# Final RMSNorm of all accumulator tiles during the last three experts, with the rows that these change patched

## The edit

`final_norm` is gone. Experts 13, 14 and 15 are unrolled, and a slot is one weight chunk of them (36 in all). Tile n of `acc` is loaded, normed in place and stored to `out` along the slots from 2 + 3n/2 on, the first eight once expert 12's rows are in `acc`, the rest once expert 13's are. The rows that expert 13 and then expert 14 change are patched: their rows are gathered from `acc` into one buffer `prow`, normed, and put into `out` over what the tiles stored; both patches begin after the last tile is stored. For expert 15 nothing is added into `acc`: its rows are gathered into `prow`, added as the result is weighed, and normed and put at the end. `bounds` gives rows of meta tokens an index past the end, which the put leaves out.

```diff
+LATE = 3
...
+def tile_slot(n):
+    return 2 + (3 * n) // 2
...
+    TILES = SEQ // P
+    FIRST = E - LATE
+    AHEAD = 3
+    assert tile_slot(TILES - 1) + AHEAD + 3 < LATE * NP - 4
+    BEFORE = [sum(tile_slot(n) < NP * k + 2 for n in range(TILES)) for k in range(1, LATE)]
...
+        xf = [mem.sb(f"p7_xf{b}", [P, D]) for b in range(3)]
+        fsq, fmean, frs, fexp = (mem.sb(f"p7_{x}", [P, TILES]) for x in ("fsq", "fmean", "frs", "fexp"))
+        prow = mem.sb("p7_prow", [SG, NG, D])
...
+                def load_rows(n, slot):
+                    wait(sp, s["sc"], 48 * (FIRST + (slot - 2) // NP))
+                    wait(sp, f_st[n % 3], 16 * (n // 3))
+                    sp.dma_start(xf[n % 3][:], dr["acc"][META + n * P:META + (n + 1) * P, :]).then_inc(f_ld[n % 3], 16)
+                def store_rows(n):
+                    wait(sp, s["fy"], n + 1)
+                    sp.dma_start(out[n * P:(n + 1) * P, :], xf[n % 3][:]).then_inc(f_st[n % 3], 16)
...
+                        if isinstance(e, int):
+                            slot = NP * (e - FIRST) + i
+                            for n in tiles_at(slot - AHEAD - 3):
+                                store_rows(n)
+                            for n in tiles_at(slot - AHEAD):
+                                load_rows(n, slot - AHEAD)
...
+                def row_squares(n):
+                    wait(act, f_ld[n % 3], 16 * (n // 3) + 16)
+                    wait(act, s["fsq"], n)
+                    act.activation(junk[:], xf[n % 3][:], ACT.Square, accum_out=fsq[:, n:n + 1]).then_inc(s["fsq"], 1)
+                def patch_squares(k):
+                    wait(act, s["pld"], 48 * (k + 1))
+                    wait(act, s["fcst"], 4)
+                    for g, (_, n) in enumerate(groups):
+                        wait(act, s["fsq"], TILES)
+                        wait(act, s["psq"], NG * k + g)
+                        act.activation(junk[0:n, :], prow[0:n, g, :], ACT.Square, accum_out=psq[0:n, k, g:g + 1]).then_inc(s["psq"], 1)
+                def last_squares(q):
+                    for g, (_, n) in enumerate(groups):
+                        wait(act, s["ys"], 4 * (E - 1) + q + 1)
+                        wait(act, s["psq"], NG * (LATE - 1) + NG * q + g)
+                        act.activation(junk[0:n, 0:QC], ys[0:n, g, q * QC:(q + 1) * QC], ACT.Square, accum_out=lsq[0:n, g, q:q + 1]).then_inc(s["psq"], 1)
...
+                            for n in tiles_at(NP * (e - FIRST) + i - 1):
+                                row_squares(n)
+                        if last and i in (4, 7):
+                            patch_squares((4, 7).index(i))
+                        if last and i > GU:
+                            last_squares(i - GU - 1)
...
+                def row_norm(n):
+                    wait(dve, s["frs"], n + 1)
+                    dve.scalar_tensor_tensor(xf[n % 3][:], xf[n % 3][:], frs[:, n:n + 1], fg[:], ALU.mult, ALU.mult).then_inc(s["fy"], 1)
+                def patch_mean(k):
+                    wait(dve, s["psq"], NG * (k + 1))
+                    dve.tensor_scalar(pmean[:, k, :], psq[:, k, :], 1.0 / D, EPS, ALU.mult, ALU.add).then_inc(s["pmean"], 1)
+                def patch_norm(k):
+                    wait(dve, s["prs"], k + 1)
+                    for g, (_, n) in enumerate(groups):
+                        last = dve.scalar_tensor_tensor(prow[0:n, g, :], prow[0:n, g, :], prs[0:n, k, g:g + 1], fg[0:n, :], ALU.mult, ALU.mult)
+                    last.then_inc(s["py"], 1)
+                def weigh_last(q):
+                    wait(dve, s["ytr"], 4 * (E - 1) + q + 1)
+                    if q == 0:
+                        wait(dve, s["gate"], E)
+                        wait(dve, s["free"], E)
+                        wait(dve, s["pld"], 48 * LATE)
+                    for g, (_, n) in enumerate(groups):
+                        part, add = (t[0:n, g, q * QC:(q + 1) * QC].rearrange("p (b c) -> p b c", b=2) for t in (ys, prow))
+                        last = dve.scalar_tensor_tensor(part, Y[0:n, :, g * P:(g + 1) * P], gates[0:n, E - 1, g:g + 1], add, ALU.mult, ALU.add)
+                    last.then_inc(s["ys"], 1)
+                    wait(dve, s["ys"], 4 * (E - 1) + q + 1)
+                    for g, (_, n) in enumerate(groups):
+                        part = slice(q * QC, (q + 1) * QC)
+                        last = dve.tensor_tensor(prow[0:n, g, part], ys[0:n, g, part], fg[0:n, part], ALU.mult)
+                    last.then_inc(s["ly"], 1)
+                def last_norm():
+                    wait(dve, s["psq"], NG * (LATE - 1) + NG * 4)
+                    dve.tensor_reduce(psq[:, LATE - 1, :], lsq[:], AX_X, ALU.add).then_inc(s["lsum"], 1)
+                    wait(dve, s["lsum"], 1)
+                    dve.tensor_scalar(pmean[:, LATE - 1, :], psq[:, LATE - 1, :], 1.0 / D, EPS, ALU.mult, ALU.add).then_inc(s["pmean"], 1)
+                    wait(dve, s["prs"], LATE)
+                    wait(dve, s["ly"], 4)
+                    for g, (_, n) in enumerate(groups):
+                        dve.tensor_scalar(prow[0:n, g, :], prow[0:n, g, :], prs[0:n, LATE - 1, g:g + 1], None, ALU.mult).then_inc(s["py"], 1)
...
+                        if isinstance(e, int) and e:
+                            slot = NP * (e - FIRST) + i
+                            for n in tiles_at(slot - 2):
+                                row_norm(n)
+                            for n in tiles_at(slot - 1):
+                                row_mean(n)
+                            if e == E - 2 and i == 3:
+                                bounds()
+                        if last and i in (4, 7):
+                            k = (4, 7).index(i)
+                            patch_mean(k)
+                            patch_norm(k)
                     if last:
-                        weigh(e, NP - 1)
+                        weigh_last(3)
+                        last_norm()
...
+                def patch_power(k):
+                    wait(pool, s["pmean"], k + 1)
+                    pool.tensor_tensor(prs[:, k, :], pmean[:, k, :], pexp[:, k, :], ALU.pow).then_inc(s["prs"], 1)
+                def patch_rows(k):
+                    for g in range(NG):
+                        pool.indirect_dma_start(prow[:, g, :], None, dr["acc"], bass.IndirectOffsetOnAxis(ap=idx[:, FIRST + k, g:g + 1], axis=0)).then_inc(s["pld"], 16)
+                def put_rows(k):
+                    for g, (_, n) in enumerate(groups):
+                        if k == LATE - 1:
+                            wait(pool, s["py"], LATE - 1 + g + 1)
+                        pool.indirect_dma_start(out, bass.IndirectOffsetOnAxis(ap=oidx[0:n, k, g:g + 1], axis=0), prow[0:n, g, :], None,
+                                                bounds_check=SEQ - 1, oob_is_err=False).then_inc(s["pst"], 16)
+                def patch(k):
+                    patch_rows(k)
+                    patch_power(k)
+                    wait(pool, s["py"], k + 1)
+                    put_rows(k)
+                    wait(pool, s["pst"], 48 * (k + 1))
...
+                    now = NP * (e - FIRST)
                     if e < E - 1:
                         gather(e + 1)
                     if e < E - 2:
-                        one_hot(e + 2)
+                        one_hot(e + 2, (lambda m: row_powers([now + 3 + m // 3] if m % 3 == 0 else [])) if now >= 0 else None)
+                        row_powers(range(now + 11, now + 14) if now >= 0 else [])
+                    elif e < E - 1:
+                        row_powers(range(now + 3, now + 14))
+                    else:
+                        row_powers(range(now + 3, now + NP))
+                        wait(pool, s["oidx"], 1)
+                        rows_stored(pool, TILES)
+                        patch(0)
+                        patch(1)
+                        patch_rows(LATE - 1)
+                        patch_power(LATE - 1)
+                        put_rows(LATE - 1)
+                        break
                     wait(pool, s["ys"], 4 * e + 4)
+                    if e >= FIRST:
+                        for b in range(3):
+                            wait(pool, f_ld[b], 16 * len(range(b, BEFORE[e - FIRST], 3)))
...
-def final_norm(nc, sem, io, dr, out):
```

More of the change, by code:

```diff
@@ L1589, in _, with experts @@
                 dve.tensor_scalar(val[:, :, 0:TURNED, 4], rest[:], 1.0, None, ALU.mult).then_inc(s["g2"], 1)
-def experts(nc, sem, io, dr, ident, slot_t, val):
+def tile_slot(n):
+    return 2 + (3 * n) // 2
+def experts(nc, sem, io, dr, out, ident, slot_t, val):
     QC = 256
@@ L1613, in experts @@
         tick = mem.sb("p7_tick", [1, 1])
+        fg, junk = mem.sb("p7_fg", [P, D]), mem.sb("p7_junk", [P, D])
+        xf = [mem.sb(f"p7_xf{b}", [P, D]) for b in range(3)]
+        fsq, fmean, frs, fexp = (mem.sb(f"p7_{x}", [P, TILES]) for x in ("fsq", "fmean", "frs", "fexp"))
+        prow = mem.sb("p7_prow", [SG, NG, D])
```

(65 more changed lines are left out.)

## The program it belongs to

```python
def _expert_choice_ffn(h, w_router, w_gate, w_up, w_down):
    cap = EC_CAPACITY * t // N_EXPERTS
    gate, idx = lax.top_k(aff.transpose(0, 2, 1), cap)
    xs = jax.vmap(lambda hb, ib: hb[ib])(h, idx)
    a = jnp.einsum('becd,edf->becf', xs, w_gate)
    u = jnp.einsum('becd,edf->becf', xs, w_up)
    y = jnp.einsum('becf,efd->becd', jax.nn.silu(a) * u, w_down)
    y = y * gate[..., None].astype(y.dtype)
    ...
    out = jax.ops.segment_sum(y.reshape(-1, d), flat, num_segments=bsz * t)
...
        h = _rmsnorm(hs, norm2_g[l])
        hs = hs + _expert_choice_ffn(h, w_router[l], w_gate[l], w_up[l], w_down[l])
    return _rmsnorm(hs[:, N_META:], final_g)
```

## The kernel as it stood

| | us |
|---|---|
| median of three (2623.05 to 2624.14) | 2623.5 |
| span of the profiled execution | 2614.7 |
| TensorE busy in the span | 2336.1 |
| VectorE busy | 1248.6 |
| GpSimd busy | 943.9 |
| ScalarE busy | 923.7 |
| a weight chunk (1024 KB), issue to landing | 5.1 to 5.4 |
| a row tile (512 KB) in the final norm, issue to landing | 6.4 |

### One profiled run, no edit

One profiled execution on the slowest core, in us unless ns is written; L12 is line 12 of the kernel. 1 busy time (PEld: TensorE's weight loads), 2 busy tenths in 40 slices (PEclk: granted clock), 3 DMA queues, 4 the chain that ended last, 5 costly groups with the idle time before them and its releaser, 6 DMA issues. The chain is left out here.

```text
span 2614.7 us, 42731 instructions
## 1 busy us (share of the span) xinstructions
PE 2336.1 (89%) x16455; PEld 2150.5 (82%) x16455; DVE 1248.6 (48%) x1496; ACT 923.7 (35%) x1114; POOL 943.9 (36%) x857
## 2 busy tenths in 40 slices
PE   7997899999944999992499999999999999999980
PEld 5886587777743888882499999999999999999980
DVE  4332243442445565555355555555555555555543
ACT  3221435253422222221134444434444444344432
POOL 1000000000023776740456444666544656544003
PEclk9998899999955999995599999999999999999995
DMA  5554687766674445430446665666665666665637
GB/s 195 161 160 145 227 268 253 264 236 233 205 245 166 149 161 187 149 124 17 148 164 196 193 189 172 193 193 195 195 194 173 188 192 198 194 190 179 186 91 278
DMA packets 336865, 486.64 MB, mean 186 GB/s; under 512 B 24580, under 2 KB 260954, under 8 KB 334736
## 3 DMA queue, kind: packets, MB, share of 16 engines
q1 hardware_dynamic: 322592, 437.40, 50.3%
q0 software_dynamic: 10752, 35.79, 6.6%
q10 hardware_dynamic: 3456, 12.58, 1.2%
HBM read 385.44 MB, written 100.27 MB: 186 GB/s over the span
## 5 line engine op out<-in xcount | busy, mean ns | idle before, releaser
L1696 DVE TENSOR_TENSOR p_w_lo<-p_raw,p_w_hi 128x2048 fp32r<-128x2048 f32 x192 | 443.8, 2312 | 230.9 <-ACT p_w_hi L1652 230.9
L1868 POOL TENSOR_SCALAR p_hot<-p_slot_no,slot_t 86x288 bf16<-86x288 f32 x365 | 496.3, 1374 | 5.0 <-DMA p_slot_no<-in_c_slot 4.5
L1652 ACT CAST p_w_hi<-p_raw 128x2048 fp32r<-128x2048 f32 x192 | 365.8, 1905 | 61.9 <-DMA p_raw<-in_w_gate 60.8
L71 PE MATMUL p_ps<-p_w_hi,p_t_hi 128*128 128x512 f32 x816 | 332.9, 408 | 29.6 <-DVE p_w_lo L669 19.0
L72 PE MATMUL p_ps<-p_w_lo,p_t_hi 128*128 128x512 f32 x816 | 323.4, 396 | 0.0
L73 PE MATMUL p_ps<-p_w_hi,p_t_lo 128*128 128x512 f32 x816 | 323.4, 396 | 0.0
L71 PE MATMUL p_U<-p_x_hi,p_w_hi 128*128 128x258 f32 x1024 | 312.0, 305 | 0.0
L71 PE MATMUL p_G<-p_x_hi,p_w_hi 128*128 128x258 f32 x1024 | 294.9, 288 | 1.4 <-DVE p_x_lo L1700 1.4
L73 PE MATMUL p_G<-p_x_hi,p_w_lo 128*128 128x258 f32 x1024 | 291.7, 285 | 0.0
L72 PE MATMUL p_G<-p_x_lo,p_w_hi 128*128 128x258 f32 x1024 | 291.1, 284 | 0.0
L73 PE MATMUL p_U<-p_x_hi,p_w_lo 128*128 128x258 f32 x1024 | 291.1, 284 | 0.0
(11 more groups left out here) (278 smaller groups left out, 4764.0 us busy)
## 6 DMA issues: line engine op xcount, KB each, us to landing
p_raw<-in_w_gate SPq DMA_DIRECT2D x64, 1024.0 KB, 5.1
p_raw<-in_w_up SPq DMA_DIRECT2D x64, 1024.0 KB, 5.2
p_raw<-in_w_down SPq DMA_DIRECT2D x64, 1024.0 KB, 5.4
p_t_hi<-s_ht SPq DMA_DIRECT2D x68, 512.0 KB, 3.6
p_t_lo<-s_ht SPq DMA_DIRECT2D x68, 512.0 KB, 4.8
s_zq<-p_zs SPq DMA_DIRECT2D x68, 256.0 KB, 5.0
s_ht<-p_t_hi SPq DMA_DIRECT2D x17, 512.0 KB, 6.1
s_ht<-p_t_lo SPq DMA_DIRECT2D x17, 512.0 KB, 6.3
```

The source lines that it names most:

```text
L71: pe.matmul(out, a_hi, b_hi, start=start, stop=False)
L1652: act.copy(w_hi[i % 3][:], raw[:, i % 4]).then_inc(s["w_hi"], 1)
L1696: dve.tensor_tensor(w_lo[i % 3][:], raw[:, i % 4], f(w_hi[i % 3][:]), ALU.subtract).then_inc(s["w_lo"], 1)
L1868: pool.tensor_scalar(hot[:, m, :], slot_no[:], slot_t[:, m % 3, at_:at_ + 1], None, ALU.is_equal).then_inc(s["hot"], 1)
```

## Measured

New time over old: 1.0076, so slower.

The changed kernel takes 2644.4 us (median of 4, 2643.2 to 2646.6) against 2623.8 us before (median of 4): ratio 1.0076, 95% interval 1.0062 to 1.0091. It is slower by 20.5 us.

A forecast was written before the change was run, and what follows sets the result against it. TensorE was taken to bound the kernel until about 2540 us, then a serial patch chain. Of the removed 58 us about 5 are gained: span 2610 against 2614.7, plus 8.8 to the median, some 2618 us, range 2601 to 2634.

The forecast's parts named there:

- the tiles fit into idle shares: Beside the weight loop: 20.6 and 16.9 us of tile work fill idle engine time, costing TensorE perhaps 4 us.
- the removal takes 58 us off the end: At the kernel's end: the final norm, running alone from 2556.5 to 2614.7, goes, some 58 us.
- the one behind expert 13's scatter: In the tile pass: ScalarE stands at a tile load behind that scatter, the source of TensorE's perhaps 4 us.
- The start of the first patch: After the last tile: expert 14's scatter starts some 12 us later, the tile's store lands at about 2508, patch 0 starts there.
- the patches share one buffer and run in series to the end: In the tail: a round takes 29 us, the row buffer is free at 2566 and filled at 2577, span 2610.
- The route named as the strongest one to the slower side: At the patches: ScalarE and VectorE waits add up, gathers slow, last products at half clock; ends at 2634 us; slower 0.20.
- The last product, forecast at up to 12 us at half clock: In expert 15's tail: 6 us at full clock, up to 12 at half, since TensorE has stood idle.

## Looking back

### Why the prediction was wrong

The prediction was 2618 us, faster by a little; measured were 2644.4 us, slower by 20.5. Of its reasons one failed, that the tiles fit into idle shares at a cost of about 4 us, and it carries the miss.

The main cause of the slowdown: the final norm of 58 us was replaced by a serial chain of 92 us (a patch being gather, norm and put of the rows that an expert changed: patch of expert 13, patch of expert 14, gather for expert 15, last product, last put) that can only begin when the last tile is stored, and the tile pass itself pushed that point back, because ScalarE comes to a tile's squares 4 us after the load was issued and the load takes 7.4 us to land (medians of the sixteen tiles). The number that shows it: with loads and stores of the tiles one slot (one weight chunk, about 6 us) earlier, nothing else, the kernel took 2619.0 us, 25.4 us less; with squares, mean and norm one slot later instead it took 2619.5 us. With no tile pass at all, but all patches, it took 2600.2 us. The other half of the cause is the chain: with the patches of experts 13 and 14 left out it took 2602.7 us. In the kernels that keep all three patches in one buffer, the time from the first patch's gather to the end is 91 to 95 us wherever the gather starts.

Point by point, with times counted from the start of expert 12's scatter:

- That the removal takes 58 us off the end was right: the norm ran from 2556.5 to 2614.7 us.
- That the tile pass fits into idle shares and costs TensorE about 4 us was wrong. This is the step that failed. The busy times had been added up rightly (21.4 us on VectorE and 16.9 on ScalarE, forecast 20.6 and 16.9), but the engines work in program order, and ScalarE stood 74.3 us at the sixteen loads. Expert 14 was weighed (its result multiplied by the gates, the last step ahead of its scatter) 28.7 us later than before, at 184.6 against 155.8: TensorE stood for 19.9 of them, and the same 1385 matmuls took 8.9 us more, as the granted clock fell in the waits (0.94 over this stretch instead of 1.00), for which the sum had no term. The prediction looked at one wait only, the one behind expert 13's scatter; with the tiles read from an array that needs no scatter, the kernel took 2638.2 us, so that wait is worth 4 to 8 us.
- The start of the first patch was forecast at 186, 12 us of it for scatter 14 and 18 for the last store behind it, and came at 221.5. Of the 35.3 us, 28.7 are the stretch above, 4.1 a later scatter 14 (16.4 us behind the weighing instead of 12.3) and 2.5 the last tile's store.
- That the patches share one buffer and run in series to the end was right, and the size was a little high: a round took 25.6 us (2553.00 to 2578.59) instead of 29, as a gather took 7.8 us (to 2560.80) and a put 8.4 (from 2570.18) rather than the 10.65 us of the adding scatter. From the first gather to the end it was 91.7 us instead of 102. With a buffer of its own for expert 15's rows the kernel took 2628.7 us, so the sharing is worth 11 to 16 us.
- 35 us later and 10 us shorter give 25, which is nearly the miss of 26 us; the shorter chain hid a part of the error in its start. The route named as the strongest one to the slower side, waits of ScalarE and VectorE at the patches and slow gathers, was not the one that was taken: the gathers were quicker than assumed, and the waits that counted lay at the tiles, ahead of the patches.
- The last product, forecast at up to 12 us at half clock, took 7.7 us, under 2 more than at full clock (below).

The Trainium skill, page "DMA: Bandwidth & Descriptors", section "Rules for kernel authors", advises to issue a DMA early, compute, and wait for it late. The runs agree: one more slot between load and wait, with the kernel at 2619.0 us instead of 2644.4, was worth 25 us here.

### What to carry to other kernels

Idle shares of an engine that works in order are room only for work whose operands are there when its turn comes. Before work is put beside a loop that is bound elsewhere, write down for each added instruction when its load is issued, when it lands (by the rows under load, not alone) and when the engine reaches it; here a lead of 4 us against 7.4 turned 17 us of squares into 74 us of waiting, and the loop never caught up because the loads are paced by the same engines. And a tail that is moved under the loop has to end sooner than it did: where a chain of gather, compute and put must follow the last piece of the moved work, its start time plus its length is the new end, so both go into the sum.

### What the runs showed of the hardware

The clock after a pause cost little at the place that was feared and more at places that were not looked at. Before the last product TensorE stands for 16.5 us (2597.0 to 2613.5); the granted clock in and behind this pause, in the changed kernel (window, length, busy time with counts of TensorE, its weight loads, VectorE, ScalarE and GpSimd, granted clock, DMA share, GB/s):

```profile
2600.00:2612.00 12.00, 0.00 (x0) 0.00 (x0) 0.00 (x0) 0.00 (x0) 3.09 (x4) 0.57 0.56 151
2612.00:2616.00 4.00, 2.48 (x12) 2.42 (x13) 3.30 (x9) 2.00 (x7) 0.00 (x0) 0.50 0.01 2
2616.00:2623.00 7.00, 7.00 (x50) 6.92 (x49) 1.41 (x4) 1.96 (x7) 0.00 (x0) 0.80 0.01 2
```

The clock is at its lower level (0.50, 1.2 GHz) when the product begins and back at the upper one (2.4 GHz) within it, so that it takes 7.7 us (2614.66 to 2622.4) where 48 matmuls at their 0.12 us of full clock take 5.8. Behind the pause of 20.4 us at patch 0 the first 21 matmuls again start 0.21 us apart instead of 0.12, which is 2 us. And the shorter waits at the tiles do the same: behind a wait of 6.9 us (at tile 8) TensorE gets through 36 matmuls in a stretch of 6 us in which it is busy throughout, where at full clock it gets through 52.

```profile
2451.50:2457.50 6.00, 1.62 (x7) 1.63 (x8) 0.41 (x3) 3.39 (x4) 2.66 (x4) 0.51 0.96 308
2457.50:2463.50 6.00, 6.00 (x36) 6.00 (x35) 3.49 (x2) 0.04 (x1) 0.00 (x0) 0.64 1.03 332
```

From scatter 12 to the end this is 14.0 us more of busy time for the same matmuls.

Indirect transfers of 258 rows, first issue to landing, differ by kind and by what runs beside them. With little beside them, the plain gather and put of a patch took 7.8 and 8.4 us and the adding scatter 10.65 us. Beside weight chunks the scatter took 13.1 us (before, 2477.94 to 2491.00), and beside weight chunks and the tile pass 15.6 us (after, 2532.48 to 2548.11).
